# Gate multiplications one pair of tokens later, low activations ahead of low weights, the residual in eight transfers

**Profiler page.** The page is one execution under the profiler, slowest core; times in us unless marked ns, Lnnn a source line. Parts: engine busy times, 40 slices in busy tenths (PEclk is TensorE's granted clock), DMA queues, the critical chain, the costliest instruction groups (busy, mean ns, idle before and its releaser), DMA issues.

```text
span 2211.1 us, 41285 instructions
## 1 busy us (share of the span) xinstructions
PE 2135.5 (97%) x13474; PEld 1985.3 (90%) x13474; DVE 1599.6 (72%) x2656; ACT 1122.6 (51%) x1866; POOL 517.9 (23%) x403
## 2 busy tenths in 40 slices
PE   7999999999999999999999999999999899899997
PEld 6888888889988988889999999998999889899996
DVE  6555566667777889986666777887887777677776
ACT  5444454446454554555555555554555444455554
POOL 0000000000002011128777873332332220211110
PEclk9999999999999999999999999999999999999999
DMA  6755554445556555565555557998888886677773
GB/s 212 242 187 187 181 167 157 147 142 209 182 190 210 164 181 185 186 210 175 176 173 170 171 169 256 313 320 322 310 311 283 294 295 223 226 267 272 269 256 132
DMA packets 133451, 482.16 MB, mean 218 GB/s; under 512 B 15310, under 2 KB 18126, under 8 KB 132870
## 3 DMA queue, kind: packets, MB, share of 16 engines
q1 hardware_dynamic: 114950, 414.27, 56.5%
q0 software_dynamic: 18432, 67.12, 7.8%
HBM read 477.09 MB, written 4.24 MB: 218 GB/s over the span
## 4 chain that ended last, share of the span: by engine, by line
PE 45%; DVE 5%; DMA 4%; issue 4%; PEld 3%; ACT 1%; POOL 0%; DVEq 0%; PEldq 0%; ACTq 0%; SPq 0%; POOLq 0%
PE ps L1854 16%; PE ps L1593 11%; PE ps L1858 9%; PE ps L1600 6%; PE ps L1841 3%; DVE lo L995 2%; PEld ps L1593 2%; DMA rows<-w_down,idx 2%; PEld ps L1600 1%; DMA rows<-u_rows,idx 1%; ACT hi L612 1%; DMA raw<-w_down 1%; DVE found_ij L1367 0%; DVE best_s L1346 0%; DMA raw<-w_u 0%
## 5 line engine op out<-in xcount | busy, mean ns | idle before, releaser
L995 DVE TENSOR_TENSOR lo<-raw,hi 128x1024 fp32r<-128x1024 f32 x760 | 946.4, 1246 | 403.4 <-PE ps L1593 124.2
L612 ACT CAST hi<-raw 128x1024 fp32r<-128x1024 f32 x760 | 794.9, 1052 | 387.6 <-DMA raw<-w_down 201.9
L1854 PE MATMUL ps<-act_now,hi 128*128 128x448 f32 x2048 | 446.9, 369 | 11.5 <-DVE act_now L1500 11.1
L1593 PE MATMUL ps<-move_u,hi 128*128 128x448 f32 x2048 | 451.9, 368 | 0.0
L1854 PEld LDWEIGHTS ps<-act_now,hi 128*128 128x128 f32 x2048 | 378.0, 190 | 41.2 <-DVE act_now L1500 10.6
L1593 PEld LDWEIGHTS ps<-move_u,hi 128*128 128x128 f32 x2048 | 371.1, 189 | 25.1
L1593 PE MATMUL ps<-move,hi 128*128 128x512 f32 x1536 | 381.5, 397 | 10.7 <-ACT hi L612 9.9
L1593 PEld LDWEIGHTS ps<-move,hi 128*128 128x128 f32 x1536 | 282.7, 190 | 65.1 <-issue 9.9
L620 ACT COPY upper<-ps 128x224 f32<-128x224 f32 (+1 forms) x224 | 80.0, 357 | 433.8 <-PE ps L1593 433.8
L586 POOL TENSOR_SCALAR one_j<-iota,j_t,gate_t 128x128 f32<-128x128 f32 x224 | 269.9, 1213 | 76.2 <-PE ps L1841 68.7
L1600 PE MATMUL ps<-move_u,lo 128*128 128x224 f32 x2048 | 267.0, 277 | 15.5 <-DVE lo L995 15.3
(11 more groups left out here) (194 smaller groups left out, 1680.6 us busy)
## 6 DMA issues: line engine op xcount, KB each, us to landing
raw<-w_u SPq DMA_DIRECT2D x256, 512.0 KB
raw<-w_down SPq DMA_DIRECT2D x256, 512.0 KB
raw<-w_qk SPq DMA_DIRECT2D x68, 512.0 KB
raw<-w_gate SPq DMA_DIRECT2D x64, 512.0 KB
raw<-w_out SPq DMA_DIRECT2D x32, 512.0 KB
raw<-w_pq SPq DMA_DIRECT2D x32, 512.0 KB
raw<-w_v SPq DMA_DIRECT2D x28, 512.0 KB
raw<-w_o SPq DMA_DIRECT2D x24, 512.0 KB
```

The source lines that it names most:

```text
L612: nc.scalar.copy(hi[slot][:], raw[slot][:]).then_inc(hi_ready, 1)
L995: nc.vector.tensor_tensor(lo[s % LOS][:], raw[s % RAW][:], hi[s % RAW][:].bitcast(F32), ALU.subtract).then_inc(lo_ready, 1)
L1593: ins = nc.tensor.matmul(ps[bank][:, 0:2 * w], hi[slot][:, col:col + P], m, start=begins, stop=ends)
L1854: return nc.tensor.matmul(ps[d][:, 0:2 * TD], hi[s % RAW][:, d * P:(d + 1) * P], act_now[s % ACTS][:], start=begins, stop=ends)
```

**Old kernel.**

| what | value |
|---|---|
| time, median of 3 runs | 2206.2 us (2204.42 to 2209.61) |
| the profiled execution's own time | 2212.93 us |
| its span in the trace | 2211.1 us |
| TensorE busy (matmul) | 2135.5 us, 97% |
| VectorE, ScalarE, GpSimd busy | 72%, 51%, 23% |
| DMA | 482.16 MB, mean 218 GB/s |
| VectorE, one `lo` of weights (L995) | 1246 ns, 760 of them |
| VectorE, one low half of activations (L1500) | 392 ns, 256 of them |
| TensorE waiting for `act_now` before high products (L1854), whole span | 11.1 us in 8 waits |
| TensorE waiting for `act_now` before low products (L1858), whole span | 13.6 us in 8 waits, longest 6.4 us |

**Computes.**

```python
def peer_ffn(h, w_pq, sub_keys, expert_u, expert_v):
    q = (t @ w_pq).reshape(n_tok, PEER_HEADS, 2, PEER_QDIM // 2)
    ...
    best_s, best_j = lax.top_k(cand_s, PEER_TOPK)            # 16 of 256 candidates for each of 8 heads
    expert_idx = jnp.take_along_axis(cand_i, best_j, axis=-1)
    gate = jax.nn.softmax(best_s, axis=-1)
    def block_fn(args):
        tb, ib, gb = args
        u = expert_u[ib]                                     # 16384 experts x 2048
        a = jax.nn.gelu(jnp.einsum('thkd,td->thk', u, tb), approximate=False)
        vv = expert_v[ib]
        return jnp.einsum('thk,thkd->td', (gb * a).astype(vv.dtype), vv)
...
x = x + peer_ffn(h, ...)
return rms_norm(x, norm_final_g)
```

**Modification.** The multiplication of finished blocks by the gates of a pair of tokens is done one chunk later, after the next pair's turn has begun; which blocks count as finished is moved with it. In stage down the low half of the activations is made ahead of the low half of the weights, and that of the second chunk already in the last body of stage u. The residual is read in eight transfers of 256 KB, one in each of bodies 2 to 9 of stage down, instead of one of 2 MB after body 0.

```diff
@@ -104,12 +104,12 @@
 
 def pairs_before(j):
 
-    return min(max(0, 2 * (j - J_KEPT + 1)), PAIRS)
+    return min(max(0, 2 * (j - J_KEPT) + 1), PAIRS)
 
 
 def blocks_before(n):
 
-    return J_KEPT + n // 2
+    return J_KEPT + (n + 1) // 2
 
 
 H2_0 = 2 * BODY
@@ -497,12 +497,19 @@
             with sp.Fori(0, CHUNKS["u"] // BODY) as it:
                 for s in range(BODY):
                     load("u", it, s)
-            for s in range(BODY):
-                load("down", 0, s)
+            for it in range(2):
+                for s in range(BODY):
+                    load("down", it, s)
             sp.wait_ge(x1_out, 16)
             sp.wait_ge(move_free, 1)
-            sp.dma_start(flat(x2[:]), x1_dram.ap()).then_inc(x2_in, 16)
-            with sp.Fori(1, CHUNKS["down"] // BODY) as it:
+            kept = x1_dram.ap().rearrange("p (k t) -> p k t", k=KT)
+            with sp.Fori(2, 2 + KT // 2) as it:
+                for s in range(BODY):
+                    load("down", it, s)
+                    if s == 1:
+                        pair = bass.ds(it * 2 - 4, 2)
+                        sp.dma_start(x2[:, pair, :], kept[:, pair, :]).then_inc(x2_in, 16)
+            with sp.Fori(2 + KT // 2, CHUNKS["down"] // BODY) as it:
                 for s in range(BODY):
                     load("down", it, s)
             for n in range(4):
@@ -1451,14 +1458,13 @@
                 nc.vector.tensor_tensor(one_i[:], x, iota128[:].unsqueeze(1).to_broadcast([P, 2, P]), ALU.is_equal
                                         ).then_inc(one_i_ready, 1)
 
-            def gated_of(it, s):
-
-                n = it * BODY + s
+            def gated_of(n):
+
                 j = blocks_before(n)
                 v.wait_ge(g_copied, n + 1)
                 v.wait_ge(act_ready, j)
                 a2 = act[:, 0:j, 2 * n:2 * n + 2].rearrange("p j u -> p u j")
-                nc.vector.tensor_tensor(a2, a2, ps[SPREAD_BANKS[s]][:, 0:2 * P].rearrange("p (u j) -> p u j", u=2)[:, :, 0:j],
+                nc.vector.tensor_tensor(a2, a2, ps[SPREAD_BANKS[n % SPREADS]][:, 0:2 * P].rearrange("p (u j) -> p u j", u=2)[:, :, 0:j],
                                         ALU.mult).then_inc(gated, 1)
 
             def multiplied_of(j, e, t=TD):
@@ -1484,7 +1490,8 @@
                 if not (last and s == 3):
                     ones_of(g if s < 3 else g + 1, (s + 1) % BODY)
                 keep_u(it, s)
-                gated_of(g, s)
+                if g or s:
+                    gated_of(g * BODY + s - 1)
                 multiply_split(it, s)
 
             body("u", UR, divide)
@@ -1492,7 +1499,6 @@
             for it in range(U0, UG - 1):
                 body("u", it, spread_gates)
             body("u", UG - 1, lambda it, s: spread_gates(it, s, last=True))
-            v.wait_ge(g_copied, PAIRS)
 
             def act_lo_of(it, s, j):
 
@@ -1502,10 +1508,12 @@
 
             def keep_and_multiply(it, s):
                 keep_u(it, s)
+                if it == UG and s == 0:
+                    gated_of(PAIRS - 1)
                 multiply_u(it, s)
                 dots_at(it, s)
-                if it == CHUNKS["u"] // BODY - 1 and s == 2:
-                    act_lo_of(0, 0, 0)
+                if it == CHUNKS["u"] // BODY - 1 and s >= 2:
+                    act_lo_of(0, s - 2, s - 2)
             for it in range(UG, CHUNKS["u"] // BODY):
                 body("u", it, keep_and_multiply)
             sum_of("u", NK - 1, 1, upper[1][:, 0:TD], TD)
@@ -1536,9 +1544,9 @@
             def down(it, half, last=False):
                 for s in range(BODY):
                     if not (last and s == 3):
+                        if it not in (0, HALF) or s:
+                            act_lo_of(it, s + 1, (it - HALF * half) * BODY + s + 1)
                         lo_of(CHUNK0["down"], it, s + 1)
-                        if not (it == HALF and s == 0):
-                            act_lo_of(it, s + 1, (it - HALF * half) * BODY + s + 1)
                     if half == 0:
                         dots_at(CHUNKS["u"] // BODY + it, s)
                     weights_at(it, s)
@@ -1563,7 +1571,7 @@
                 down(it, 0, last=it == HALF - 1)
             for s in range(2):
                 act_lo_of(HALF, s, s)
-            v.wait_ge(x2_in, 16)
+            v.wait_ge(x2_in, 16 * KT // 2)
             keep_tiles(0)
             lo_of(CHUNK0["down"], HALF, 0)
             for it in range(HALF, 2 * HALF):
```

**Effect.** About level: a run takes 0.34% less time than it did.

The changed kernel takes 2197.1 us (median of 20 runs, 2188.54 to 2205.73), the kernel before, run beside it, 2203.1 us (20 runs, 2196.44 to 2217.88). The ratio over all runs is 0.9966 (the two medians alone give 0.9973), with a 95% interval of 0.9951 to 0.9981: faster by 4 to 11 us.

The account below looks back on a forecast made before the run. TensorE was taken to bound the kernel where the change acts; stage-down gains of 2.5 + 3 + 1 = 6.5 us led from 2206.2 to 2199.7 us, 8 times in 10 between 2190 and 2208.

Parts of the forecast that it names:

- The spread stage was counted as nothing: Spread stage: TensorE busy 100.00 of 100 us, waiting for none of VectorE's 109.8 us idle time; gain counted as nothing.
- what VectorE stood still for: Spread stage: VectorE idles 109.8 us before multiplying by the spread gates, until ScalarE has applied its gelu.
- TensorE's waits between 1700 and 1850 us: Stage down: some five even-chunk waits for low activations shrink by up to 1.25 us each; 3 of 6.0 us counted.
- The guess that fewer waits would make the rows scarcer: Stage down: a TensorE that waits less asks for gathered rows sooner, so only 3 of 6 us counted.
- The start of stage down: First 60 us of stage down: 3.4 us lost; residual in eight parts and second low activation ahead return about 2.5 us.
- TensorE's wait of 6.4 us near the middle of stage down: Near the middle of stage down: a 6.4 us wait behind a gathered row stays, no gain counted.
- The waits for low halves elsewhere in stage down: Down stage outside 1700 to 1850 us: similar waits add a gain of about 1 us.
- The way to the other side: Stage down: residual's parts delay raw chunks and rows by 1 us in each of eight bodies, ending near 2214 us.

**Why the total was right and two of its steps were wrong.**

The forecast was 2199.7 us, 6.5 us less than before, all of it from stage down; the kernel took 2197.1 us, 6.0 us less than the kernel before, run beside it. That the two are so close is luck: the gain did not come from where the sum had it.

**The spread stage was counted as nothing, and it is the main cause.** In this stage, where a small product on TensorE spreads the gates of a pair of tokens over the experts at every chunk, VectorE stood still for 109.8 us before its multiplications by the gates. The step that failed is "TensorE waits for none of it: I count nothing for it". The reason given, a TensorE that is busy for 100.00 of 100 us, was a misreading. Its matrix products overlap, and their ends in the profile are modelled (before, a group of eight ends at 1108.15 us, after the next has begun at 1107.98), so gaps of 0.2 us vanish in the busy column. With nothing changed but the gate multiplication, moved one pair of tokens later, the stage falls from 339.4 to 328.9 us, by 10.5 us, and the kernel reaches a ratio of 0.9971 (0.9946 to 0.9996), that of the whole change (0.9966). The mechanism was shown by leaving the multiplication in place and putting the one-hot operand of the next spread product (a small matrix that VectorE makes in 0.42 us) ahead of VectorE's subtraction of 1.22 us: the stage fell to 329.0 us and the kernel to a ratio of 0.9942 (0.9918 to 0.9966), though VectorE still idled for 89.9 us. TensorE did not wait for the multiplication, but for the small operand made behind it, 0.19 us at every second chunk. A sign of it stood in the profile before: 669, 659 and 651 products in three successive stretches of 100 us of the same work, against 678 or 679 in each after. The prediction also misread what VectorE stood still for: not ScalarE's gelu, but ScalarE's copy of the gates for the later blocks (`act<-ps`, a COPY of 0.45 us).

The Trainium skill ("Perfetto Trace Analysis", Identifying the Most-Contended Engine) says that the busy share of matrix products is a poor measure of how near a kernel is to its limit, and that the busy share of the weight loads is a good one. The trace agrees: between 1100 and 1200 us the busy time of products stays at 100.00 us while that of the weight loads rises from 94.59 to 96.13 us.

**TensorE's waits between 1700 and 1850 us were to give back 3 us,** by making the low half of the activations ahead of that of the weights. This step failed too. TensorE's waits before high products did vanish there, from 6.0 to 0.2 us, but those before low products, where the prediction had no gain and no loss, grew from 4.6 to 11.0 us. Both come from rows of the other 32 tokens that land late, for which VectorE, in program order, stands still; a low half made earlier only decides which product shows the wait. With the order of the low halves changed alone, the ratio was 1.001 (0.9992 to 1.0028) and TensorE's waits for the low halves in stage down summed to 25.5 us against 24.7 before. With the additions of the first half of the changed kernel not waiting for their rows, the waits between 1680 and 1850 us fell to 1.1 us (2.0 us with the old order of the low halves) and stage down got 12.5 us shorter. The guess that fewer waits would make the rows scarcer is open: VectorE's wait for them grew from 16.3 us to 24.3 us over the same part of the stage, but it was 20 to 23 us in the profiles of each part of the change alone as well.

What the profile after does have less of there is time at the low clock. Two stretches before, and the whole of it after (the granted clock is the third number from the end):

```profile
1750.00:1800.00 50.00, 46.30 (x284) 43.44 (x284) 39.04 (x47) 23.96 (x37) 12.42 (x11) 0.97 0.85 304
1800.00:1850.00 50.00, 47.60 (x300) 45.08 (x299) 35.06 (x43) 23.85 (x36) 9.40 (x8) 0.97 0.79 283
```

```profile
1700.00:1850.00 150.00, 138.74 (x868) 129.76 (x867) 115.72 (x150) 70.03 (x106) 39.51 (x27) 1.00 0.79 278
```

The mean high product fell from 375 to 367 ns there. With the gate multiplication moved alone the granted clock was 0.97 over the 150 us, and stage down took 687.9 us, against 684.4 before. With the order of the low halves changed alone the clock was 0.98, as before; when the first half's additions did not wait for their rows, it was 1.00 there. Why it stayed at 1.00 in the profile of the changed kernel is open.

**The start of stage down was to give 2.5 us,** by the residual in eight parts and a second low activation made ahead. Right in kind, smaller in size: TensorE is busy 58.41 of the first 60 us after, 56.66 before, so 1.75 us. The residual in eight parts alone gave 1.06 us there, and no gain in the time that could be measured (1.001, 0.9988 to 1.0032); the low activations first alone gave none there (55.58 us).

**TensorE's wait of 6.4 us near the middle of stage down was to stay.** It did, with 7.9 us, and 8.0 us with the first half's additions not waiting. The waits for low halves elsewhere in stage down, for which 1 us was counted, fell from 4.7 to 1.2 us between the two profiles; no run shows which part did it.

**The way to the other side** was a loss to about 2214 us, if the residual's eight parts made weights and rows later. With the eight parts alone the median was 2212.38 us against 2206.14, but the ratio 1.001 (0.9988 to 1.0032) neither shows a loss nor excludes one of up to 7 us.

What stays open: whether the two changes to stage down together are worth something. Stage down was 676.7 us in the one profile of the changed kernel and 683 to 688 us in five profiles with one or none of them, but the time of the whole change (0.9966) cannot be told from that of the gate multiplication alone (0.9971). If the spread stage gives its 10.4 us in every execution (it took 328.9 to 329.0 us in all five profiles with the operand early), the measured 4 to 11 us leave, by this estimate, nothing for stage down on the average, or a loss.

**What to carry to other kernels.**

A busy column at 100% is not proof that an engine loses nothing: count its instructions in equal stretches, or take the period of one body, and compare it with a shorter body or with the sum of its parts. When an engine executes in order, an idle wait on it costs what stands behind that wait, not the wait itself; moving the small operand that the next engine needs ahead of it can be worth as much as removing it. Before moving work around a wait, ask what it waits for: if that is a transfer that lands late, another order only renames the wait.

**What the runs showed of the hardware.**

TensorE's granted clock fell during its longest wait in stage down. In the changed kernel it stood idle for 7.9 us until 1883.5 us, and the granted clock went from 1.00 to 0.50 within that wait (0.80 on the average from 1870 to 1883 us); two stretches behind the wait (the granted clock is the third number from the end):

```profile
1883.00:1888.00 5.00, 4.50 (x16) 4.23 (x17) 2.09 (x4) 0.00 (x0) 1.16 (x1) 0.50 0.62 211
...
1890.00:1895.00 5.00, 5.00 (x34) 4.77 (x34) 4.10 (x6) 2.83 (x5) 1.48 (x1) 1.00 0.59 217
```

The granted clock was 0.50 (1.2 GHz) from 1883 to 1888 us, with 16 products in 5 us, and 1.00 (2.4 GHz) from 1890 us on, with 34. The eight low products behind the wait took 2.02 us, where 16 take 1.94 us at 1.00, and the next 16 high products 4.67 us, where 3.42 us pass at 1.00. So the wait cost about 2.3 us more than its 7.9 us, an estimate from these rows. The Trainium skill ("TensorE: Matmul & The Clock Gate", Part 1: The HAM clock gate) says that "the default state is throttled, and activity releases the throttle"; the trace agrees, with 0.50 behind the idle time and 1.00 once TensorE had worked again. The clock can fall without such a long wait: in the kernel before it was 0.50 from 1772 to 1774 us, where no single wait between 1700 and 1850 us was longer than 2.4 us, and the 16 high products that began at 1770.95 us took 4.97 us. The small gaps of the spread stage had no such effect: its granted clock was 1.00 before and after.
